# Input and output by channel, and the late modulation blocks of layer 0 moved into its attention

### What does this kernel compute?

```python
# D_MODEL 1024, BATCH 8, SEQ 2048, DEPTH 2, CTX_LEN 256, 8 heads and 2 kv heads of 64, D_FF 2816
def adaln(cvec, w_mod, b_mod):
    m = jax.nn.silu(cvec) @ w_mod + b_mod
    return m.reshape(cvec.shape[0], 6, D_MODEL)

for l in range(DEPTH):
    m_lat = adaln(c, w_mod[l], b_mod[l]); m_ctx = adaln(c_ctx[None], w_mod[l], b_mod[l])
    hc = modulate(rmsnorm(cx, norm1[l]), m_ctx[:, 0], m_ctx[:, 1])     # context: k, v (all mixers if not last)
    hl = modulate(rmsnorm(lat, norm1[l]), m_lat[:, 0], m_lat[:, 1])
    zl = hl @ w_in[l]                  # q, k, v, short conv, Fourier, pooling, four gates of 1024
    lat = lat + m_lat[:, 2][:, None, :] * token_mixers(zl, ...)   # attention, conv, 2-D FFT, pooling
    hf = modulate(rmsnorm(lat, norm2[l]), m_lat[:, 3], m_lat[:, 4])
    lat = lat + m_lat[:, 5][:, None, :] * conv_ffn(hf, w_up[l], w_conv_ffn[l], w_down[l])
    # the context goes the same way, except in the last layer
return rmsnorm(lat, final_norm)        # (BATCH, SEQ, D_MODEL), float32
```

### What does the change do?

x, ctx and the output are laid out by channel in HBM (the host transposes them), so `turn_in`, `turn_out`, their evacuations and the identity are gone; x is loaded straight into `latT` and `cxT` in halves of four channel blocks, and the final scale writes into `latT`, from which halves are stored. x tiles 3 and 4 are issued once block 6 of `w_mod` has landed. The order of squares, norm and `kvf` in layer 0 is rewritten. Blocks 8 to 23 of layer 0 join those of layer 1 in one list of 40, of which three go beside each of the chunks 0 to 11 and two beside 12 and 13. The ring has seven slots instead of four, for which the DMA scratch area is set to 4096.

```diff
+MODS = [(0, blk) for blk in range(8, 24)] + [(1, blk) for blk in range(24)]
 def mods_in(l, ci):
-    return [2 * ci, 2 * ci + 1] if l < DEPTH - 1 and ci < 12 else []
+    if l or ci > 13:
+        return []
+    n0 = 3 * ci if ci < 13 else 38
+    return list(range(n0, n0 + (3 if ci < 12 else 2)))
+
+def mod_turns(l, ci):
+    first = {1 + i: range(2 * i, 2 * i + 2) for i in range(8)}
+    if ci == 13:
+        first = {5: range(0, 3), 6: range(3, 6), 7: range(6, 9), 8: range(9, 12), 9: range(12, 16)}
+    second = {12: range(0, 5), 13: range(5, 10), 14: range(10, 16)}
+    third = {15: range(0, 6), 16: range(6, 11), 17: range(11, 16)}
+    return list(zip(mods_in(l, ci), (7, 6, 7), (first, second, third)))
+NRING = 7
...
-    nc = bass.Bass("TRN2", target_bir_lowering=False)
+    nc = bass.Bass("TRN2", target_bir_lowering=False, dynamic_dma_scratch_size=4096)
...
-        latT = sb("latT", [128, 8, SEQ], F32)
+        latT = sb("latT", [128, 4, 8, 512], F32)
-        ring = sb("ring", [128, 4, 2048], BF16)
+        ring = sb("ring", [128, NRING, 2048], BF16)
...
 # tensor_program (turn_in and turn_out removed)
-                for ti in range(5):
-                    if l:
-                        last_downs(l - 1, ti)
-                    else:
-                        turn_in(ti)
-                    if ti:
-                        sums(l, 0, ti - 1)
-                    if l and ti > 1:
-                        kvf(l, ti - 2)
-                    if l == 0 and ti:
-                        mod_block(0, 2 * ti - 2)
-                        mod_block(0, 2 * ti - 1)
-                sums(l, 0, 4)
-                for ti in range(3 if l else 0, 5):
-                    kvf(l, ti)
-                    for blk in late_mods(ti) if l == 0 else []:
-                        mod_block(0, blk)
+                if l:
...
+                else:
+                    for ti in range(3):
+                        mod_block(0, 2 * ti)
+                        mod_block(0, 2 * ti + 1)
+                        sums(0, 0, ti)
+                    mod_block(0, 6)
+                    mod_block(0, 7)
+                    for ti in range(5):
+                        kvf(0, ti)
+                        if ti < 2:
+                            sums(0, 0, ti + 3)
...
                 def beside(ci, ki):
-                    if mods_in(l, ci) and ki >= 12:
-                        blk = mods_in(l, ci)[(ki - 12) // 3]
-                        n = (ki - 12) % 3
-                        if n == 0:
-                            claim("md", l + 1, blk, b=7 - blk % 2)
-                            pe.wait_ge(at("scb"), at("wmod", l + 1, blk))
-                        mod_steps(l + 1, blk, [range(0, 6), range(6, 11), range(11, 16)][n])
+                    for n, b, turns in mod_turns(l, ci):
+                        if ki in turns:
+                            if turns[ki][0] == 0:
+                                claim("md", *MODS[n], b=b)
+                                pe.wait_ge(at("scb"), at("wmod", *MODS[n]))
+                            mod_steps(*MODS[n], turns[ki])
...
             for ti in range(1, 5):
                 last_downs(DEPTH - 1, ti)
                 if ti > 1:
                     sums(DEPTH, 0, ti - 1)
-                if ti > 2:
-                    turn_out(ti - 2)
             sums(DEPTH, 0, 4)
-            turn_out(3)
-            turn_out(4)
...
 # scalar_program, layer 0
-                for ti in range(5):
-                    if l == 0:
-                        for k in range(8):
-                            evac(resid(ti, k), bank("xt", ti, k)[:, 0:CW[ti]], ("xt", ti, k), ("x", ti, k))
+                for ti in range(5 if l else 3):
                     squares(l, 0, ti)
...
+                    norm_rstd(0, 0, 2)
                     for ti in range(5):
-                        shift1(l, ti)
+                        shift1(0, ti)
+                        if ti in (0, 1):
+                            squares(0, 0, ti + 3)
                         if ti:
-                            kvf(l, ti - 1)
-                    kvf(l, 4)
+                            kvf(0, ti - 1)
+                            if ti < 3:
+                                norm_rstd(0, 0, ti + 2)
+                    kvf(0, 4)
...
 # vector_program
+                    if l == DEPTH:
+                        dve.wait_ge(at("sq", l, 0, ti, k))
+                        e.scalar_tensor_tensor(resid(ti, k), resid(ti, k), g, rstd1_at(ti), ALU.mult, ALU.mult).then_inc(
+                            *up(norm_done, n, frees=[rn] if k == 7 else []))
+                        continue
...
             for ti in range(1, 5):
                 last_adds(DEPTH - 1, ti)
-                if ti > 2:
-                    scale1(DEPTH, ti - 2, 1)
-            scale1(DEPTH, 3, 1)
+                if ti > 1:
+                    scale1(DEPTH, ti - 1, 1)
             scale1(DEPTH, 4, 1)
...
 # gpsimd_program
                 for ti in range(5):
-                    for blk in late_mods(ti) if l == 0 else []:
-                        load_mod(0, blk)
                     rotate(("k", l, 0, ti))
-                for i in range(2, 8):
-                    load_in(l, i)
+                    if ti < 4:
+                        load_in(l, ti + 2)
+                load_in(l, 6)
+                load_in(l, 7)
...
-                for blk in mods_in(l, 0):
-                    load_mod(l + 1, blk)
+                for n in range(5) if l == 0 else []:
+                    load_mod(*MODS[n])
...
-                    for blk in mods_in(l, ci + 1):
-                        load_mod(l + 1, blk)
+                    for n in mods_in(l, ci):
+                        if n + 5 < len(MODS):
+                            load_mod(*MODS[n + 5])
...
 # sync_program
-            for gi in range(5):
-                n = x_tiles(gi)
-                src = ctx_d if gi == 0 else x_d[(gi - 1) * 512:gi * 512, :]
-                st = stage[:, (gi % 2) * 4096:(gi % 2 + 1) * 4096].rearrange("p (t d) -> p t d", t=4)
-                if gi > 1:
-                    sp.wait_ge(free(("xd", gi - 2)))
-                e.dma_start(out=st[:, 0:n, :], in_=src.rearrange("(t p) d -> p t d", p=128)).then_inc(
-                    *up(x_in[gi % 2], ("xd", gi), step=16))
+            for ti in range(5):
+                if ti == 3:
+                    sp.wait_ge(at("wmod", 0, 6))
+                for h in range(2):
+                    dst = cxT[:, 4 * h:4 * h + 4, :] if ti == 0 else latT[:, ti - 1, 4 * h:4 * h + 4, :]
+                    src = ctx_d[:, 4 * h:4 * h + 4, :] if ti == 0 else x_d[ti - 1, :, 4 * h:4 * h + 4, :]
+                    e.dma_start(out=dst, in_=src).then_inc(*up(x_in[2 * ti + h], ("x", ti, h), step=16))
...
             for ti in range(1, 5):
-                sp.wait_ge(at("os", ti, 7))
-                e.dma_start(out=out_d[(ti - 1) * 512:ti * 512, :].rearrange("(s p) d -> p s d", p=128),
-                            in_=ost[:, (ti - 1) % 2, :, :]).then_inc(*up(out_in[(ti - 1) % 2], ("out", ti), step=16))
-            sp.wait_ge(at("out", 3), at("out", 4))
+                for h in range(2):
+                    sp.wait_ge(at("nt", DEPTH, 0, ti, 4 * h + 3))
+                    e.dma_start(out=out_d[ti - 1, :, 4 * h:4 * h + 4, :], in_=latT[:, ti - 1, 4 * h:4 * h + 4, :]).then_inc(
+                        *up(out_in[h], ("out", ti, h), step=16))
+            sp.wait_ge(at("out", 4, 0), at("out", 4, 1))
```

More of the change, by code:

```diff
@@ L447, in plan @@
         ring.add(("win", l, 1))
-        if l == 0:
-            for blk in range(8, 24):
-                ring.add(("wmod", 0, blk), ahead=blk % 2)
         for ti in range(5):
@@ L466, in plan @@
         for ci, (ti, j, kts) in enumerate(chunks_of(l)):
-            for blk in mods_in(l, ci):
-                ring.add(("wmod", l + 1, blk), ahead=blk % 2)
+            for n in mods_in(l, ci):
+                ring.add(("wmod", *MODS[n]), ahead=n % 5)
             for ki in range(len(kts)):
@@ L509, in din @@
         return nc.dram_tensor(name, list(shape), dt, kind="ExternalInput").ap()
-    x_d = din("x", [SEQ, D])
-    ctx_d = din("ctx", [CTX, D])
+    x_d = din("x", [4, 128, 8, 512])
+    ctx_d = din("ctx", [128, 8, CTX])
     smalls_d = din("smalls", [128, NS])
@@ L525, in build_once @@
     wdn_d = din("wdn", [DEPTH, NFF, 128, 1024])
-    out_d = nc.dram_tensor("out", [SEQ, D], F32, kind="ExternalOutput").ap()
+    out_d = nc.dram_tensor("out", [4, 128, 8, 512], F32, kind="ExternalOutput").ap()
     with contextlib.ExitStack() as es:
@@ L574, in build_once @@
         rot_done, sum_done = (signal(n) for n in ("rot_done", "sum_done"))
-        ring_in = [signal(f"ring_in{i}") for i in range(4)]
+        ring_in = [signal(f"ring_in{i}") for i in range(NRING)]
         mh_in = [signal(f"mh_in{i}") for i in range(3)]
         wdn_in = [signal(f"wdn_in{i}") for i in range(6)]
-        x_in = [signal(f"x_in{i}") for i in range(2)]
```

(74 more changed lines are left out.)

17 lines of the change are left out of this document (1 added, 16 removed).

### What does the profiler show before the change?

How to read it: one execution, slowest core, us unless ns; L and a number is a source line. 1 busy time by engine, 2 the same in 40 slices (tenths; PEclk the granted TensorE clock), 3 DMA queues, 4 the chain that set the end, 5 groups by cost and what they waited for, 6 DMA issues and landing times.

```text
span 2978.3 us, 44258 instructions; the slowest of 8 cores (2966.2 to 2978.3 us)
## 1 busy us (share of the span) xinstructions
PE 2702.6 (91%) x14156; PEld 1225.3 (41%) x14156; DVE 1832.0 (62%) x2473; ACT 1467.3 (49%) x2128; POOL 469.5 (16%) x507
## 2 busy tenths in 40 slices
PE   4669899989999989999986789999999999999996
PEld 3336233225455445554543352222444433444443
DVE  0513455555446679888897234555445568888897
ACT  5614899952222653332227349999322265333235
POOL 0100111123443310000000001111343330000000
PEclk8779999989999999999998899999999999999998
DMA  9451233021121031220210310000221203122202
GB/s 215 90 126 33 51 54 53 15 40 29 35 45 27 9 62 31 42 37 15 36 30 15 87 19 9 4 4 15 45 45 26 45 16 59 20 43 43 43 15 114
DMA packets 44158, 129.86 MB, mean 44 GB/s; under 512 B 4384, under 2 KB 5536, under 8 KB 43936
## 3 DMA queue, kind: packets, MB, share of 16 engines
q0 software_dynamic: 31264, 94.52, 18.5%
q1 hardware_dynamic: 12672, 32.50, 3.4%
HBM read 213.12 MB, written 8.39 MB: 74 GB/s over the span
## 4 chain that ended last, share of the span: by engine, by line
PE 81%; ACT 6%; DMA 5%; DVE 4%; issue 3%; POOL 0%; DVEq 0%; ACTq 0%; SPq 0%; POOLq 0%
PE ps L732 80%; DMA big<-x 2%; ACT mreg L1246 2%; DMA mreg<-dftl 2%; DVE tf L1523 1%; DMA ring<-wmod 1%; ACT hT L1137 1%; ACT hT L1116 1%; ACT hT L1263 1%; PE ps L820 0%; ACT mreg L1116 0%; ACT L1120 0%; PE ps L1090 0%; DVE KTt L1637 0%; DMA out<-hT 0%
## 5 line engine op out<-in xcount | busy, mean ns | idle before, releaser
L732 PE MATMUL ps<-hT,ring 128*128 128x512 bf16 (+1 forms) x6416 | 1447.4, 371 | 23.9 <-ACT hT L1263 7.8
L732 PEld LDWEIGHTS ps<-hT,ring 128*128 128x128 bf16 x6416 | 630.1, 99 | 720.8 <-issue 57.9
L1246 ACT ACTIVATE mreg<-ps 128x1024 bf16<-128x1024 f32 (+1 forms) x584 | 561.6, 1025 | 56.9 <-PE ps L732 47.3
L1256 ACT ACTIVATE tb<-ps 128x512 bf16<-128x512 f32 (+1 forms) x288 | 164.4, 573 | 484.5 <-PE ps L732 472.3
L1149 ACT ACTIVATE pbuf<-ps 128x512 bf16<-128x512 f32 (+1 forms) x396 | 218.5, 570 | 356.4 <-PE ps L732 272.2
L732 PE MATMUL ps<-mreg,VA 128*128 128x512 bf16 (+1 forms) x1168 | 359.2, 385 | 32.6 <-DVE tf L1523 32.3
L1412 DVE SCALAR_TENSOR_TENSOR latT<-ps,vecs,latT 128x512 f32<-128x512 f32 x384 | 281.5, 746 | 83.3 <-PE ps L732 82.9
L1569 DVE TENSOR_TENSOR tf<-ps,tb 128x512 f32<-128x512 f32 (+1 forms) x216 | 142.8, 661 | 281.3 <-ACT tb L1256 115.3
L732 PE MATMUL ps<-big,KTt 64*128 64x512 bf16 (+1 forms) x1168 | 228.9, 387 | 35.6 <-ACT mreg L1246 27.6
L732 PE MATMUL ps<-big,mreg 128*128 128x512 bf16 (+1 forms) x864 | 228.2, 373 | 23.6 <-DVE big L1643 23.1
L1742 POOL TENSOR_TENSOR rs<-rs,tf 128x512 f32<-128x512 f32 (+1 forms) x144 | 173.5, 1205 | 385.7 <-DVE tf L1569 384.9
(11 more groups left out here) (119 smaller groups left out, 2544.5 us busy)
## 6 DMA issues: line engine op xcount, KB each, us to landing
ring<-wmod POOLq DMA_DIRECT2D x48, 512.0 KB, 5.4
ring<-win POOLq DMA_DIRECT2D x48, 512.0 KB, 7.2
ring<-wup POOLq DMA_DIRECT2D x44, 512.0 KB, 5.3
big<-x SPq DMA_DIRECT2D x4, 2048.0 KB, 21.0
mreg<-dftl SPq DMA_DIRECT2D x32, 256.0 KB, 3.0
out<-hT SPq DMA_DIRECT2D x4, 2048.0 KB, 7.6
mreg<-wdn POOLq DMA_DIRECT2D x24, 256.0 KB, 6.8
cbt<-wbr POOLq DMA_DIRECT2D x16, 320.0 KB, 8.3
```

The source lines that it names most:

```text
L732: ins = e.matmul(out, a, b, start=start and i == 0, stop=stop and i == n - 1)
L1246: e.activation(out=mh2_at(n)[:, :, 0:W], in_=ps[:, b0:b0 + 2, 0:W], func=AF.Exp, scale=0.125).then_inc(*up(exp_done, n, frees=[("s", l, pi ...
L1256: e.activation(out=tb_at(n, CW[ti]), in_=bank("g", l, c, ti, i)[:, 0:CW[ti]], func=AF.Sigmoid).then_inc(*up(gate_done, n, frees=[("g", l, ...
```

### How fast was the old version?

| what | before |
|---|---|
| time, median of 3 runs | 2985.15 us (2976.7 to 2986.77) |
| span of the profiled execution, slowest core | 2978.3 us |
| spans of the 8 cores | 2966.2 to 2978.3 us |
| PE busy, share | 2702.6 us, 91% |
| VectorE busy, share | 1832.0 us, 62% |
| ScalarE busy, share | 1467.3 us, 49% |
| share of the chain that ended last: PE / ScalarE / DMA | 81% / 6% / 5% |

### What was predicted before the run?

The prediction took the first 211 us to be bound by transfers and a PE they feed, and ScalarE to pace attention. Start, attention and end summed as 2985 - 57 + 2 - 10 = 2920 us, range 2896 to 2948.

### Did it help?

Faster: a run takes 1.6% less time than it did.

The changed kernel took 2939.83 us (median of 4 runs, 2937.35 to 2944.95), the kernel before 2985.96 us beside it: a ratio of 0.9844, 95% interval 0.9819 to 0.9869, 46 us less. That is clear of the interval, but under 2%. In some executions, of the kernel before among others, all four cores of one half of the chip (0 to 3 or 4 to 7) are granted a lower clock and take some per cent longer, and all times here are medians over the other executions. The first lines are from the page of the changed kernel, core 5, then from the list of cores (span, mean granted clock).

What follows compares the result with a forecast made beforehand.

Steps and rivals of the forecast that it cites:

- Faster: Whole kernel: the forecast gave faster a chance of 0.96, same 0.02 and slower 0.02.
- The start: Stretch before attention: fewer transfers, no transposes or staging; minus 57 us net after squares, norm and DFT tables give some back.
- both halves: Start: modulation blocks leave, giving nearly 34 us; x needs no staging buffer, so projections begin earlier, minus 24 us.
- Projections were to begin at 65 us: Start: K/V/Fourier projections begin near 65 us instead of 88.60, as x no longer waits for a staging buffer; minus 24.
- The blocks were to give 34 us: Start: the 34 us of waits for modulation weight blocks go nearly whole, with 16 of 24 blocks taken out.
- the DFT tables: Start: these tables still come three at a time and keep their 25 us, 7.7% of the chain.
- Attention: Attention chunks: ScalarE sets the pace, and a third block's 0.8 us nearly fits PE's 1.5 us idle; plus 2 us.
- The end: Last adds, scales and store: scales end some 3 us earlier, a half store of some 5 us follows; minus 10 us.
- The strongest way to slower: Attention: a late modulation block stops PE some 5 us in each of 14 chunks, about 2992 us; slower had chance 0.02.

### Why was the prediction right in its direction and too large in its size?

Forecast were 2920 us, in a range of 2896 to 2948; measured were 2940 us, 46 us less than before and not 65. Faster was given a chance of 0.96. The time fell, clear of the interval, but by 1.6%, so if faster means by 2% or more, that was too sure. The changed kernel was measured twice, 2939.8 us first and 2926.5 us later, with the kernel before at 2986.0 and 2978.1 us beside it. The stretches below are means over the eight cores, the changed kernel's from the second measurement.

The main cause of the gain is that the start lost waits for transfers and the work that they fed: the first exponential of attention moved from 296 to 246 us. Sixteen modulation blocks taken out of the start, with the order of loads that goes with them, are worth 28 to 31 us of these 50; x by channel, with no transposes and no staging, and the new order of squares and norms that came with it, 19 to 22 us. With the blocks alone moved the kernel took 2951.3 us, with the blocks put back into the otherwise changed kernel 2964.8, with both parts 2926.5, against 2978 to 2980 before.

- **The start, forecast -57 us: measured -50.4.** The mechanism was right in both halves, the total some 7 us too large, and its terms missed in opposite directions, so that part of the agreement is luck. Projections were to begin at 65 us instead of 88.6, minus 24. On core 3, in the first measurement, they began at 55.5 us, but TensorE then stood 12.5 us and went on at 75.4, 13 us earlier than before: x tile 3, issued only when block 6 of the modulation weights had landed, came at 72.7 us, where the last tile came at 71.0 before, and ScalarE had its squares ahead of the evacuation that TensorE needed. With the squares set behind that evacuation TensorE went on 10.8 us earlier and the first exponential came only 2.8 us earlier, so the stall explains under 3 of the 7 us; the waits behind it take over. The blocks were to give 34 us; from there to the first matmul behind the projections it is 43.6 us instead of 85.8 on core 3, 42 less, since beside 35 us of waits for late blocks some 8 us of their matmuls went (an estimate from 0.94 us for the matmuls of two blocks). From that matmul to the first exponential little changed (127 us before, 129 now), and the DFT tables hold 25 us of the chain before and after, as forecast.
- **Attention, forecast +2 us: measured +6.5.** Here the term was mis-sized. TensorE's idle time, 1.5 us in 20, seemed enough for a third block, with ScalarE setting the pace. But it is an average over a chunk. From key tile 3 to tile 12, half of the chunk, TensorE was busy without a pause already before (10.57 of 10.57 us); at tiles 0 to 7 it also has one matmul of the next query projection, and the first of the three blocks stands at tiles 1 to 8. That half now takes 10.85 us, and the chunk goes from 20.12 to 20.46 us. Over chunks 0 to 11 this makes about 4 us. The chunk after the one in which VectorE also forms the second set of modulation vectors adds 1.4 us (20.1 to 21.5), and chunks 12 and 13, which had no block before, 1.4 us together.
- **The end, forecast -10 us: measured 0.** This is the step that failed. The prediction took VectorE's adds and scales as one stream at 0.67 us and removed the transposes, copies and half of the store behind it. The diff also moved the scale of a tile ahead of the adds of the tile two further on, one tile behind instead of two. VectorE runs its program in order, so it waited 6.4, 2.3 and 2.3 us for norms, and the next adds, squares and sums waited behind it. With the scales two tiles behind again, and nothing else changed, the stretch from the first of the last adds to the end went from 59.7 to 51.0 us, where the kernel before has 59.5, and the kernel took 2919.5 us. So the forecast saving was there, 8.5 of 10 us, and an order of four calls kept it hidden. TensorE's granted clock falls in this stretch, to 0.76 over 20 us, where it was 1.00 with the transposes in its pauses; it still falls to 0.86 with the scales two behind, and the stretch is short all the same. So the lower clock is not what held the end.
- **Not forecast: the start of layer 1, -5.4 us.** It takes 146.0 us instead of 151.4 in the changed kernel, also with only the blocks moved, and 145.0 with four slots, but 156.3 with the blocks put back and the loads of `win` in their old place behind the K heads. In the three shorter ones some of these loads stand between the K heads; in the kernel before, with 151.4, none do. That this is the cause was not isolated.
- **Not forecast: pairs of cores.** The time is that of the slowest core. In the first measurement two to four cores took 8 to 28 us more than the rest in every run, in the profiled one with a granted clock of 0.81 for some 160 us, a level between the two of 1.2 GHz (0.5) and 2.4 GHz (1.0). In the second all cores of the profiled execution were within 4 us. Between the two measurements lie 13 us, but 8 of them are also between those of the kernel before, whose cores in the first are known for one execution only (2966 to 2978 us), and the intervals of the two ratios overlap (0.9844, 0.9819 to 0.9869, and 0.9829, 0.9800 to 0.9857). So the pairs lengthened the profiled execution by some 12 us (2938 against at most 2926 on the other four cores), and how much of the missing gain is theirs is not shown.
- **The strongest way to slower** was a late block that stops TensorE in attention, some 5 us a chunk. It is real, and what kept it away is the number of slots with the loads that they allow ahead: with four slots and two blocks loaded ahead instead of five TensorE waited up to 7.8 us for a block, a chunk took 3.4 us more, attention 43 us more, and the kernel 2969.6 us. Before this was tried the slots had been expected to matter little.

So -50 at the start, +7 in attention, -5 at the start of layer 1 and 0 at the end make -48 us in the mean of the cores, where -65 was forecast. By the slowest core it was -52 us in the second measurement (2978.1 to 2926.5) and -46 in the first one, with the pairs of cores in it.

### What carries over to other kernels?

Work moved from a stretch bound by transfers into one bound by another engine was nearly free here only with its loads far enough ahead (+6.5 us with five blocks ahead, +50 with two): count the blocks per period against the slots, and look at the fullest steps of the period, not at its mean idle time. When a diff takes work off the end of a chain, check also whether it changed the order of the calls on the engine that sets it: here an engine that asked for a norm one tile too early gave back all that the removed work saved. And when the slowest of eight cores sets the time, read all eight spans before you explain a difference of half a per cent.

### What did the runs show of the hardware?

- A granted clock of 0.81 held on two pairs of cores, at different times of the same execution, and gave 481 matmuls in 79.7 us of busy TensorE, where another core at 0.98 made 549 in 74.8 us: 0.82 of the rate. None of the eight cores had it in the six profiles taken later, the changed kernel's repetition among them, nor in that of the kernel before.
- With the DMA scratch area at 4096 GpSimd still issued seven loads of 512 KB within 3.9 us of each other (1.55 to 5.41 us), and no wait for the area shows in the trace.
- A half store of 1 MB from the end's tiles landed after 4.0 us in the median, the 2 MB store before after 7.6.
